# Splitting the weight buffers of a two-block transformer kernel differently: four raw and four split slabs in place of six and three

### What does this kernel compute?

```
# first block
h = rmsnorm(x); u = h @ w_in                       # 1024 x 7172
y = four mixers on slices of u                     # short conv, stick-breaking, SSM, MoBA
x = x + (sum_i sigmoid(u_g[i]) * (y[i] @ w_branch[i])) @ w_o
x = x + (silu(g) * up) @ w_down                    # g, up = rmsnorm(x) @ w_gate_up, hidden 2816
x = rmsnorm(x)
# second block
x = x + retention_mixer(rms_norm(x))               # w_in 1024 x 6144, w_out 2048 x 1024
x = x + swiglu(rms_norm(x))                        # hidden 2816
x = x + fourier_mixer(rms_norm(x))                 # w_out 1024 x 1024
t = rms_norm(x)
gates = softmax over the top 2 of 8 of (t @ w_router)
for e in range(8):                                 # hidden 3584 per expert
    x = x + gates[:, e] * (silu(t @ w_gate[e]) * (t @ w_up[e])) @ w_down[e]
out = rms_norm(x)
```

### Which lines change?

Each raw buffer takes 8 KB of a partition and each split buffer, high and low together, 16 KB. Two raw buffers are given up for one split buffer, so the total stays at 96 KB of a partition. Everything that follows from the two constants changes with them: the load of slab n waits for the low split of slab n-4 in place of n-6, and the high split of slab n waits for TensorE's last use of slab n-4 in place of n-3.

```diff
 SLAB = 2048
-NRAW = 6
-NSPLIT = 3
+NRAW = 4
+NSPLIT = 4
```

### What does the profiler show before the change?

The page is one execution under the profiler, slowest core; times in us unless marked ns, Lnnn a source line. Parts: engine busy times, 40 slices in busy tenths (PEclk is TensorE's granted clock), DMA queues, the critical chain, the costliest instruction groups (busy, mean ns, idle before and its releaser), DMA issues.

```text
span 1878.1 us, 24592 instructions
## 1 busy us (share of the span) xinstructions
PE 1864.1 (99%) x10336; PEld 1612.6 (86%) x10336; DVE 1454.5 (77%) x1170; ACT 1162.3 (62%) x957; POOL 7.6 (0%) x14
## 2 busy tenths in 40 slices
PE   9999999999999999999999999999999999999998
PEld 8988898899888988999888888888888888888886
DVE  6576677747666777655889889898898898988987
ACT  5466455536444445444877767777677777777776
POOL 0000000000000000010000000000000000000000
PEclk9999999999999999999999999999999999999999
DMA  9444565554553656542999999999999999999994
GB/s 316 158 152 163 164 213 193 188 180 158 196 185 114 194 185 195 186 135 91 330 371 370 364 339 354 370 368 366 338 348 375 370 359 358 347 369 371 362 369 167
DMA packets 244853, 503.74 MB, mean 268 GB/s; under 512 B 7760, under 2 KB 73424, under 8 KB 244224
## 3 DMA queue, kind: packets, MB, share of 16 engines
q1 hardware_dynamic: 244096, 499.42, 75.3%
q0 software_dynamic: 496, 2.56, 0.4%
q10 hardware_dynamic: 144, 0.12, 0.0%
HBM read 501.01 MB, written 1.05 MB: 267 GB/s over the span
## 4 chain that ended last, share of the span: by engine, by line
PE 92%; DVE 3%; ACT 2%; issue 1%; DMA 1%; SPq 0%; ACTq 0%; DVEq 0%
PE ps L1045 11%; PE ps L1047 10%; PE ps L1046 10%; PE ps L512 7%; PE ps L464 6%; PE ps L465 6%; PE ps L466 6%; PE ps L1066 5%; PE ps L1068 5%; PE ps L1067 5%; PE ps L514 3%; PE ps L686 1%; ACT w_hi L1190 1%; PE ps L846 1%; PE ps L688 1%; PE ps L847 1%
## 5 line engine op out<-in xcount | busy, mean ns | idle before, releaser
L1640 DVE TENSOR_TENSOR w_lo<-raw,w_hi 128x2048 fp32r<-128x2048 f32 (+1 forms) x474 | 1082.1, 2288 | 316.2 <-ACT w_hi L1190 314.7
L1190 ACT ACTIVATE w_hi<-raw 128x2048 fp32r<-128x2048 f32 (+1 forms) x474 | 906.8, 1915 | 544.3 <-PE ps L466 170.3
L1045 PE MATMUL ps<-w_hi,xg_hi 128*128 128x512 f32 x896 | 354.0, 395 | 1.8 <-DVE w_lo L1640 1.5
L1047 PE MATMUL ps<-w_hi,xg_lo 128*128 128x512 f32 x896 | 349.4, 390 | 0.0
L1046 PE MATMUL ps<-w_lo,xg_hi 128*128 128x512 f32 x896 | 349.0, 390 | 0.0
L1045 PEld LDWEIGHTS ps<-w_hi,xg_hi 128*128 128x128 f32 x896 | 168.3, 188 | 38.5 <-issue 5.2
L512 PE MATMUL ps<-ht,w_hi 128*128 128x512 f32 x576 | 200.5, 393 | 0.1
L1047 PEld LDWEIGHTS ps<-w_hi,xg_lo 128*128 128x128 f32 x896 | 168.1, 188 | 36.0
L1046 PEld LDWEIGHTS ps<-w_lo,xg_hi 128*128 128x128 f32 x896 | 168.4, 188 | 33.1
L1066 PE MATMUL ps<-w_hi,a_hi 128*128 128x512 f32 x448 | 175.3, 391 | 0.2 <-DVE w_lo L1640 0.2
L1068 PE MATMUL ps<-w_hi,a_lo 128*128 128x512 f32 x448 | 174.4, 389 | 0.0
(11 more groups left out here) (368 smaller groups left out, 2635.5 us busy)
## 6 DMA issues: line engine op xcount, KB each, us to landing
raw<-in_moe_w_gate SPq DMA_DIRECT2D x112, 1024.0 KB, 6.9
raw<-in_moe_w_up SPq DMA_DIRECT2D x112, 1024.0 KB, 7.0
raw<-in_moe_w_down SPq DMA_DIRECT2D x112, 1024.0 KB, 6.9
raw<-in_w_in SPq DMA_DIRECT2D x27, 1024.0 KB, 5.2
raw<-in_ret_w_in SPq DMA_DIRECT2D x24, 1024.0 KB, 5.0
raw<-in_w_gate_up SPq DMA_DIRECT2D x22, 1024.0 KB, 5.0
raw<-in_w_down SPq DMA_DIRECT2D x11, 1024.0 KB, 4.9
raw<-in_dense_w_gate SPq DMA_DIRECT2D x11, 1024.0 KB, 5.1
```

The costliest lines, as they stand in the source:

```text
L1045: pe.matmul(k.ps[:, bank, :], x_hi[:, i, own], hi[:, c, :], start=i == 0, stop=False)
L1047: mm = pe.matmul(k.ps[:, bank, :], x_lo[:, i, own], hi[:, c, :], start=False, stop=i == KD - 1)
L1190: act.activation(k.hi_slab(n)[:, c], k.raw_slab(n)[:, c], ACT.Copy).then_inc(k.sem["split_hi"], 1)
L1640: dve.tensor_tensor(k.lo_slab(n)[:, c], k.raw_slab(n)[:, c], k.hi_slab(n)[:, c].bitcast(F32), ALU.subtract).then_inc(k.sem["split_lo"], 1)
```

### How fast was the old version?

| | before |
|---|---|
| time, median of 3 runs | 1880.39 us (1879.12 to 1881.02) |
| the profiled execution: time, span | 1879.72 us, 1878.1 us |
| TensorE matmul busy | 1864.1 us (99%) |
| VectorE busy, of it low splits | 1454.5 us (77%), 1082.1 us |
| ScalarE busy, of it high splits | 1162.3 us (62%), 906.8 us |
| mean DMA share and rate, 290 to 470 us | 0.53, 177 GB/s |
| mean DMA share and rate, 1300 to 1500 us | 0.99, 359 GB/s |
| TensorE clock granted, as a share of full speed | 0.998 |

### What did the forecast say?

TensorE was taken to set the pace in the expert stage. From 0 to -1 us for rare waits and 0 to +3 us for starved splits, the prediction was 1881 us, range 1877 to 1896.

### Faster or slower?

The kernel needs nearly the same time, 0.38% more.

The changed kernel takes 1888.57 us, median of 9 runs (1884.52 to 1893.05), against 1881.02 us (1879.12 to 1883.05, 9 runs) of the kernel before in the same comparison: ratio 1.0038, 95% interval 1.003 to 1.0047. It is slower by some 7.5 us, and its runs spread over 8.5 us where those of before spread over 3.9 us. The profiled execution is one of the quickest, 1884.82 us with a span of 1883.3 us, so the trace shows 5.2 us of the 7.5.

A forecast was written before the change was run, and what follows sets the result against it.

The forecast's parts named there:

- 0 to -1 us won: Expert stage: splits running one slab further ahead remove TensorE's rare waits for a split slab, 0 to -1 us.
- 0 to +3 us lost: Loads start later with four raw buffers, so starved splits cost 0 to +3 us.
- The comparison of the turn with the pace: Expert stage: a raw buffer is bound 11.6 us; four buffers allow 4 x 2.91 = 11.6 us, just enough.
- the landing would shrink to 6 us: Expert loads: fewer in flight means less queueing, landing falls from 7.0 to about 6 us, loop closes in 10.6 us.
- six recorded waits of TensorE for a split slab: Expert stage: TensorE waited for a split slab only 6 times, 1.5 us in all.
- what could be won anywhere: Whole kernel: TensorE is busy 1864.1 of 1878.1 us, most of the rest at the ends; at most 3 us.
- The strongest way to slower: Expert stage: landing stays 7.0 us, splits' delays add 0.4 us a loop; 336 slabs at 3.0 us cost 30 us, 1910 us.

### Why the sum was too small on both sides

**The forecast.** It was 1881 us, with 1877 to 1896 as the range and "within 0.2%" as the likeliest outcome (0.56); the kernel took 1888.57 us, 0.38% slower. The terms of the sum, 0 to -1 us won and 0 to +3 us lost, reach only 1884 us. That the measured time lies in the range is in part luck: the range was drawn wider than the sum, and the two terms were both too small, with opposite signs.

**The cause.** The change is slower by 7.5 us because four raw buffers are too few for the loads of the expert stage: a turn of a raw buffer (load, high split, low split) lasted 12.0 us or more in a quarter of the cases where TensorE's mean pace allows 11.6 us, so that the splits and then TensorE fall behind. With the raw depth cut to four in the experts alone, and nothing else changed, the kernel took 1890.27 us, ratio 1.0055; with depth five it took 1882.48 us, ratio 1.0003. With the bytes of an expert load halved, the changed kernel took 1877.77 us against 1882.36 us for the old buffers with the same half loads. A gain of 4.6 us with short loads and a loss of 7.5 us with whole ones: by these two differences the late landings cost the changed kernel some 12 us.

**The comparison of the turn with the pace was right.** The prediction set 7.0 us of landing and 4.6 us for the two splits with their waits against 4 x 2.91 us and called it just enough. It is the quantity that decides: 11.6 against 11.6 us has no margin, and five buffers, with 14.6 us, show no wait for a load at all between 1000 and 1860 us.

**That the landing would shrink to 6 us was wrong for this change.** It stayed at 7.0 us (6.9 before). It did shrink, to 6.1 us, when the depth was cut to four with three split buffers. What the traces show is that with four split buffers ScalarE took a slab 0.02 us after it landed (median) and with three 1.04 us after, and that 2.4 and 2.1 loads were in flight on average from 1000 to 1860 us. That the earlier split sends the next load out sooner into the same queue, and that this keeps the landing long, is argued and not shown. The DMA engines were busy nearly all the time in the kernel before and in the changed one: 0.99 at 359 GB/s and 1.00 at 361 GB/s from 1300 to 1500 us.

**A median was used where the spread matters.** The landings range from 4.6 to 9.1 us. A loop that closes at the median is late half of the time, and half of the turns did last longer than 11.6 us. The fourth split slab did not cover all of these. The runs of the changed kernel spread over 8.5 us and those of raw depth four in the experts over 21 us (1883.67 to 1904.57), against 3.9 us before; a loop without margin would explain this, but it is not shown. The term put at 0 to 3 us was some 12 us.

**The gain was under-counted.** The prediction put it at 0 to 1 us from six recorded waits of TensorE for a split slab, 1.5 us in all, and what could be won anywhere at 3 us at most, from TensorE's busy time. With half loads the fourth split slab shortened the experts from 979.6 to 975.7 us, 3.9 us. What it removes is above all a gap of TensorE after the gathering of tokens for the next experts, when VectorE's 1.22 us step stands ahead of the low splits. These are the very six waits of the prediction. The table counts for each only the 0.25 us that TensorE's array stood idle behind the modelled end of the last matmul; the next matmul started 0.64 us after the one before it, 0.42 us behind the usual 0.227 us. The line of the weight loads shows the gap whole, but names no releaser. The weight loads of the kernel before, from 1335.5 us on (idle time before in brackets):

```profile
1335.96 0.19 PEld L1068 LDWEIGHTS ps<-w_hi,a_lo 128*128 128x128 f32 x1
1336.79 0.19 PEld L1045 LDWEIGHTS ps<-w_hi,xg_hi 128*128 128x128 f32 x1 [0.65 <-issue]
1336.90 0.19 PEld L1046 LDWEIGHTS ps<-w_lo,xg_hi 128*128 128x128 f32 x1
```

In the expert stage before TensorE got a slab late 8 times. Seven of these are gaps of 0.4 us between two matmuls of slabs, six of them behind such a gathering, and with four split slabs and half loads the seven are gone: 2.9 of the 3.9 us. The Trainium skill, "Perfetto Trace Analysis", section "Optimization Strategy", says that the same gap coming back on the engine that should be saturated can mean that SBUF has no room for the next tile. The trace agrees: the gap recurs with 0.65 us before the first weight load of such a slab, and the runs with half loads show that one more split slab closes it.

**The strongest way to slower was the right mechanism at the wrong size.** The prediction's way to a loss, landings that stay at 7.0 us and splits that come 0.4 us later, was priced at 30 us, as if every turn lasted 12.0 us. The turns of the changed kernel lasted 11.65 us on average. The two profiled executions with the changed expert stage lost 2.2 and 9.0 us there.

**What was neither a cause nor foreseen.** The slower cadence in the feed-forward stages (353.3 against 346.5 ns a pair, up to 3 us) and the longer stretch at 1.2 GHz at the router (3.4 us more, 1.3 us of time) add to the profiled difference, but they do not decide. The stretch at 1.2 GHz is not shown to come from the change: with half loads on the old buffers, the very program of the kernel before up to there, the clock did not fall at the router at all, where the kernel before had 3.4 us. With the old split depth ahead of the experts the quick cadence came back, and the kernel still took 1889.59 us, ratio 1.0047. In five profiled executions that ran with three split buffers there, beside that of the kernel before, the quick cadence held in 15, 15, 30, 0 and 30 of 36 slabs, two different counts (15 and 30) with the very program of the kernel before in that part; both executions with four split buffers there had 0. Whether four split buffers make the slow cadence certain stays open.

### What carries over to other kernels?

Where a buffer is released by one engine, refilled by a load and used through further steps, add up a whole turn at the slowest landings, not at the median, and compare it with the number of buffers times the consumer's mean step; here 11.6 us against 11.6 us lost 0.4% and 11.6 against 14.6 us lost nothing. Here one more buffer behind the splits did not replace two under the loads, with the DMA engines busy 0.99 of the time. To size a gap of TensorE, take the distance between the starts of two matmuls and not the idle time in a table of waits: here 0.42 us against 0.25 us. And to see whether a change to the buffering fails by the loads, halve the bytes under the old and the new depth, as a measurement whose output is not used: here the sign turned.

### What did the runs show of the hardware?

- TensorE has more than one steady cadence for the same pair of matmuls (512 and then 256 columns) at full clock: 353.3 ns and 346.5 ns. In the kernel before it went over to the quicker one after a gap (0.58 us between two starts in place of 0.36 us) and stayed there to the end of the stage. With five raw and three split buffers the same gap of 0.58 us came and it stayed at 353.3 ns. What sets it was not found.
- In the expert stage a 512-column matmul started every 0.227 us at 2.4 GHz. The Trainium skill, "TensorE: Matmul & The Clock Gate", section "Back-to-back issue gap", gives some 131 ns a matmul for a sustained stream of weight loads and matmuls of 512 columns, and N / 2.4 + 2.5 ns, 216 ns, for a single matmul by itself. The trace does not agree with the first and is 5% above the second; for these float32r matmuls with a weight load before each the measured 0.227 us decides.
- In the expert stage a 1 MB load landed at best in 4.9 us before and in 4.6 us after, and a 512 KB load in 3.3 us. By these, 512 KB more cost 1.3 to 1.6 us, and 1.7 to 2.0 us do not depend on the size; this is an estimate from two sizes only. The Trainium skill, "DMA: Bandwidth & Descriptors", section "Anatomy of one DMA — SWDGE (gpsimd) path", gives about 2.0 us for the fixed part of loads issued by GpSimd; the estimate for these loads, issued by SyncE, comes out near it. At 359 GB/s the median of a 1 MB load was 2.0 us above its best, 6.9 us, and the slowest took 8.8 us.
